# Where the second token tile's transposes stand when a sub-layer is entered, in a hybrid encoder

## The edit

In a feed-forward, the transposes of tile 1 are issued between the second and the third unit of tile 0 and no longer behind the third. Attention enters with v and q of tile 0, then the transposes of tile 1, then v and q of tile 1; before, only v was done by tile, and q for both tiles together. With that, ScalarE and VectorE split one more unit before the norm of tile 1 that precedes attention.

```diff
         def ahead_of_norm(s, t):
-            if t and s + 1 < len(subs) and subs[s + 1][0] in ("ssd", "conv"):
+            if t and s + 1 < len(subs) and subs[s + 1][0] in ("ssd", "conv", "attn"):
                 return last_unit[s] + 2
             return last_unit[s] + AHEAD_OF_NORM[subs[s][0]][t]
@@ head_units
                 if s == 0:
                     turn_x(s, 0)
+                between = subs[s][0] == "ffn"
                 for t in range(NT):
                     if s == 0 and t + 1 < NT:
                         turn_x(s, t + 1)
-                    if s and (t or not early_turn(s)):
+                    if s and (not between if t else not early_turn(s)):
                         turn_x(s, t)
                     for i, u in enumerate(us):
+                        if between and t == 0 and i == len(us) - 1:
+                            turn_x(s, 1)
                         banks[u] = project(u, [t], banks.get(u), arriving=(s, t) if i == 0 else None)
@@ attention, on TensorE
-                    head_units(s, [names[("v", 0)]])
+                    head_units(s, [names[("v", 0)], names[("q", 0)]])
...
                     banks = {}
-                    for what in "qk":
-                        project(names[(what, 0)], range(NT))
+                    project(names[("k", 0)], range(NT))
```

## What the kernel has to compute

```python
D_MODEL, SEQ, DEPTH, FFN_DIM = 1024, 256, 4, 4096

def layer_norm(x, g, b):
    mu = jnp.mean(x, axis=-1, keepdims=True)
    var = jnp.mean(jnp.square(x - mu), axis=-1, keepdims=True)
    return (x - mu) * lax.rsqrt(var + EPS) * g + b

def sq_relu_mlp(x, w_in, w_out):
    return jnp.square(jax.nn.relu(x @ w_in)) @ w_out

def reference(x, ...):
    alpha = (2.0 * DEPTH) ** 0.25
    for i in range(DEPTH):
        ...
            h = na_mixer(x, ...)      # (x @ w_qkv), windowed attention with a bias, (@ w_out)
        x = layer_norm(alpha * x + h, ln_mix_g[i], ln_mix_b[i])
        x = layer_norm(alpha * x + sq_relu_mlp(x, ffn_w_in[i], ffn_w_out[i]),
                       ln_ffn_g[i], ln_ffn_b[i])
    return x
```

## Baseline

| what | before |
|---|---|
| time, median of 3 (lowest to highest) | 1594.33 us (1593.66 to 1594.9) |
| the profiled execution: its time, its span | 1592.47 us, 1590.6 us |
| PE busy | 1470.5 us, 92% of the span |
| DVE busy | 997.9 us, 63% |
| ACT busy | 769.1 us, 48% |
| chain that ended last | PE 63%, DVE 21%, ACT 7%, issue 6% |
| w_high of one unit (ACT L1004), mean | 1900 ns |
| w_low of one unit (DVE L1364), mean | 2284 ns |

### One profiled run, no edit

How to read it: one execution, slowest core, us unless ns; L and a number is a source line. 1 busy time by engine, 2 the same in 40 slices (tenths; PEclk the granted TensorE clock), 3 DMA queues, 4 the chain that set the end, 5 groups by cost and what they waited for, 6 DMA issues and landing times.

```text
span 1590.6 us, 24788 instructions
## 1 busy us (share of the span) xinstructions
PE 1470.5 (92%) x9837; PEld 1357.3 (85%) x9837; DVE 997.9 (63%) x1227; ACT 769.1 (48%) x1103; POOL 212.5 (13%) x245
## 2 busy tenths in 40 slices
PE   6879997799999999999999999999779998699996
PEld 6779987699989989999899789998779998599995
DVE  4768877555557566455754465556778788565455
ACT  3667675244433334444355434442576776244441
POOL 1122322152230000000000000000012241100000
PEclk9889998899999999999999999999889999799998
DMA  7645643266675544655553236555745464245551
GB/s 228 195 152 154 218 159 133 77 183 219 180 235 169 186 159 159 212 187 187 184 164 128 80 133 211 178 194 161 210 140 186 160 194 151 80 145 177 208 195 44
DMA packets 198193, 266.98 MB, mean 168 GB/s; under 512 B 11768, under 2 KB 167824, under 8 KB 198080
## 3 DMA queue, kind: packets, MB, share of 16 engines
q1 hardware_dynamic: 188032, 237.53, 45.3%
q0 software_dynamic: 9200, 27.55, 5.8%
q10 hardware_dynamic: 848, 0.32, 0.1%
HBM read 264.19 MB, written 1.18 MB: 167 GB/s over the span
## 4 chain that ended last, share of the span: by engine, by line
PE 63%; DVE 21%; ACT 7%; issue 6%; POOL 2%; DMA 1%; SPq 0%; DVEq 0%; ACTq 0%; POOLq 0%
PE acc L557 28%; PE y L681 26%; DVE w_low L1364 6%; DVE conv L1496 6%; PE acc L570 4%; ACT w_high L1004 2%; POOL small L459 1%; DVE E L1526 1%; ACT square L1140 1%; PE y L570 1%; DVE E L1536 1%; DMA raw<-in_ssd_w_in 1%; POOL small L460 1%; DVE gate L1578 1%; DVE E L1565 1%
## 5 line engine op out<-in xcount | busy, mean ns | idle before, releaser
L557 PE MATMUL acc<-xT,w_high 128*128 128x256 f32 (+1 forms) x3392 | 625.2, 286 | 2.7 <-DVE xT L1428 1.1
L1364 DVE TENSOR_TENSOR w_low<-raw,w_high 128x2048 fp32r<-128x2048 f32 (+1 forms) x226 | 514.5, 2284 | 110.1 <-ACT w_high L1004 82.0
L557 PEld LDWEIGHTS acc<-xT,w_high 128*128 128x128 f32 x3392 | 538.8, 195 | 7.8 <-issue 3.5
L1004 ACT ACTIVATE w_high<-raw 128x2048 fp32r<-128x2048 f32 (+1 forms) x226 | 428.6, 1900 | 223.4 <-PE y L681 82.8
L557 PE MATMUL acc<-xT,w_low 128*128 128x256 f32 (+1 forms) x1696 | 483.5, 285 | 0.0
L681 PE MATMUL y<-w_high,opT 128*128 128x512 f32 x1408 | 403.4, 396 | 5.6 <-DVE opT L1516 3.9
L557 PEld LDWEIGHTS acc<-xT,w_low 128*128 128x128 f32 x1696 | 329.5, 194 | 0.0
L681 PEld LDWEIGHTS y<-w_high,opT 128*128 128x128 f32 x1408 | 264.1, 191 | 58.9 <-issue 7.0
L681 PE MATMUL y<-w_low,opT 128*128 128x512 f32 x704 | 226.3, 395 | 0.0
L1383 DVE TENSOR_TENSOR opT<-conv,opT 128x512 fp32r<-128x512 f32 x56 | 38.8, 693 | 267.4 <-issue 236.8
L570 PE MATMUL acc<-w_high,xT 128*128 128x256 f32 (+1 forms) x960 | 188.0, 297 | 14.7 <-DVE xT L1428 9.3
(11 more groups left out here) (182 smaller groups left out, 1188.6 us busy)
## 6 DMA issues: line engine op xcount, KB each, us to landing
raw<-in_ffn_w_in SPq DMA_DIRECT2D x128, 512.0 KB, 4.6
raw<-in_ffn_w_out SPq DMA_DIRECT2D x128, 512.0 KB, 4.4
raw<-in_ssd_w_in SPq DMA_DIRECT2D x96, 512.0 KB, 5.1
E<-cumsum_dram POOLq DMA_DIRECT2D x32, 512.0 KB, 6.2
raw<-in_ssd_w_out SPq DMA_DIRECT2D x32, 512.0 KB, 4.4
raw<-in_sc_w_in SPq DMA_DIRECT2D x24, 512.0 KB, 4.7
raw<-in_na_w_qkv SPq DMA_DIRECT2D x24, 512.0 KB, 4.6
raw<-in_sc_w_out SPq DMA_DIRECT2D x8, 512.0 KB, 4.4
```

The source lines that it names most:

```text
L557: mm = nc.tensor.matmul(bank[:, c * SEQ:(c + 1) * SEQ][:, span], w[:, col:col + P], xT[:, k, low, span], start=(k == 0 and part == 0), sto ...
L1004: nc.scalar.activation(w_high[:, u % SPLIT, 0:k * c], raw[:, u % RAW, 0:k * c], ACT.Copy).then_inc(w_high_done, 1)
L1364: V.tensor_tensor(w_low[:, u % SPLIT, 0:k * c], raw[:, u % RAW, 0:k * c], f(w_high[:, u % SPLIT, 0:k * c]), ALU.subtract).then_inc(w_low_d ...
```

## Timing with the edit

The kernel now needs 0.63% more time.

| what | before | after |
|---|---|---|
| time, median (lowest to highest, runs) | 1594.24 us (1593.66 to 1594.9, 4) | 1604.09 us (1603.68 to 1605.66, 4) |
| the profiled execution: its time, its span | 1592.47, 1590.6 us | 1604.29, 1602.4 us |
| PE waiting for the normed tokens ahead of `turn_x`, in total | 4.5 us | 13.8 us |
| PE waiting for xT ahead of L570 | 9.3 us | 5.1 us |

The ratio is 1.0063, 95% interval [1.0046, 1.0081]: the change costs 9.9 us.

A forecast was written before the change was run, and what follows sets the result against it. TensorE was taken to bound the kernel, with waits at sub-layer entries running through tile 1's norm on VectorE. Losses of 6.0 + 1.2 + 2.2 = 9.4 us gave 1603.7 us; the forecast was 1603.5 us, range 1600.3 to 1607.5.

The forecast's parts named there:

- this mechanism: Feed-forward entries: tile 1 is asked for 2.88 us earlier, the norm comes no sooner, TensorE idles about 2.9 us.
- Its rival: Tile 1's norm waits on something the new order releases: 1590 us; faster by over 0.2% was given chance 0.04.
- the size of a feed-forward entry: Second feed-forward entry: tile 1 starts at about 606.4, not 604.43, 2.0 us lost; first and fourth alike, 6.0 us together.
- The third entry: Third feed-forward entry: norm's first half ends 1.8 us into the third unit's place; 1.2 us lost.
- Attention: Attention entry: v, q and k end at about 801.8, before at 799.64; 2.2 us lost.
- 4.8 us more matmul time for q by tile: Attention entry: q by tile costs 10.67 us where q for both tiles costs half of 11.75.
- the norm arrive one weight split later: Attention entry: VectorE splits q first, so the norm's first half ends near 785.05, not at 781.57.
- the sum of 9.4 us: Whole kernel: 6.0 for three feed-forward entries, 1.2 for the third and 2.2 for attention, giving 1603.7 us.

## Review

### Why the forecast of a loss held, and what it missed

**Main cause.** In the feed-forwards TensorE now asks for tile 1 one unit before VectorE has normed it. VectorE's order is unchanged, so the norm comes no sooner; TensorE stands idle in front of the transposes (2.93 us at the second feed-forward entry), and the third unit of tile 0, which used to fill that time, is done afterwards. With the feed-forward part alone the kernel took 1605.89 us against 1593.02 us, and with the transposes one unit earlier still it took 1619.15 us and the wait was 5.8 us. The forecast named this mechanism, and 1603.5 us (1600.3 to 1607.5) against 1604.09 us measured (1594.24 us before). Its rival, that the norm itself waits on something that the new order releases, did not come true: at the second entry the norm's first half began 3.28 us later than before, exactly the lag brought along from the first entry.

**The step that failed: the size of a feed-forward entry.** The forecast gave 2.0 us each to feed-forward entries 1, 2 and 4 (entry 3 is the one behind attention) by letting the moved third unit take its usual 2.88 us. It took 3.83, 4.37 and 4.22 us, and the entries lost 3.2 to 3.3 us each. The missing term is the granted clock: after the idle time and the transposes it showed 0.51 and 0.63 in the two stretches of the third unit at entry 2, the low level of 1.2 GHz for most of it. At entries 1 and 4 it fell a little sooner, and the transposes took 1.78 and 1.48 us where they took 1.32 us at entry 2. With 22 otherwise useless matmuls put into the wait, the clock read 1.00 and the unit took 2.87 to 2.88 us at those three entries, with the same splits and transfers beside it. The Trainium skill, page "TensorE: Matmul & The Clock Gate", Part 1, section "What's actually happening", says that the engine's clock is throttled by default and that activity releases it; this case's trace agrees, with 0.51 after 2.93 us of idleness and 1.00 where the same wait was filled. The Trainium skill, the same page, "Part 4: PE-mode transpose", adds that transposes do not count as activity as matmuls do; no run here shows that, since eight transposes stood in both kernels.

**The third entry.** There the normed tile comes in the middle of the third unit's old place, and the forecast gave it 1.2 us; it lost 1.0 us, its third unit ran in 2.88 us with the clock at 1.00. That the usual length fitted here was luck in part: a wait of 1.61 us left the clock alone in both traces of the whole change, but with the feed-forward part alone, in its two traces, the wait was 1.78 and 1.81 us and the unit took 4.00 and 3.95 us, and with the waits at the other entries filled it was 1.69 us and the unit took 4.17 us.

**Attention.** The forecast set 4.8 us more matmul time for q by tile against waits that go, and had the norm arrive one weight split later; it gave 2.2 us lost by the end of k. The trace has 2.4 us, and TensorE, done with q of tile 0 at 792.44 us, found tile 1 normed (the norm's last step began at 790.71 us). The attention part alone cost 3.9 us (1596.96 against 1593.02 us; by the interval, 0.5 to 5.3 us).

**What the sum did not hold.** Past its entry, attention gave 2.9 us back. Two stretches at the low clock, near 880 and 905 us in the kernel before (0.57 over 880 to 884 us), are gone in the changed kernel: a `w_out` half there (12 matmuls of attention's output product) took 2.98 us and not 4.58. In the traces of either part alone both stretches are there. On one chip the whole change took 1605.87 us and the feed-forward part alone 1605.75 us, so beside the feed-forward part the attention part cost nothing that the runs can show; what its entry costs came back in these stretches and at the third feed-forward entry. The tail of the last SSD, however, ran longer at a low clock (36 matmuls in 11.28 us, 9.81 before), 1.4 us lost. So it was luck in part that the sum of 9.4 us came near the measured 9.9 us: 3.8 us too little at three entries (9.8 us and not 6.0) and the 1.4 us of the last SSD stood against the 2.9 us not foreseen in attention. With these three the sum is 11.7 us, and the two profiled spans differ by 11.8 us; the medians differ by less, and the profiled run of the kernel before, at 1592.47 us, was faster than all of its four timed ones.

**Open.** Why the clock stays up at the end of attention in the whole change was not found. The wait ahead of the first stretch is the same, 1.69 us before the change and after it. The new order of attention is not needed for it: with the feed-forward part alone and its waits filled, the same half took 2.97 us behind the same 1.69 us, while the later one took 4.47 us. And only one or two traces of each kernel stand behind this, while the mean granted clock of the 20 timed runs of the kernel before went from 0.959 to 0.966, so the time at the low level differs between runs of one kernel as well.

### What to carry to other kernels

Asking for data earlier helps only if they are there: first read when the producer ends, and place the request so that the units in front of it just fill the time until then. Here, at the second feed-forward entry, three units filled it to within 0.1 us, and a unit of 2.88 us moved behind the request cost 3.2 to 3.3 us. Count an idle gap on TensorE of the length seen here (2.93 us) twice, for its own time and for the matmuls behind it at half the clock, and measure parts together as well as alone: of 3.9 us for one part nothing could be measured beside the other.

### What was not expected of the hardware

- After an idle gap of 2.93 us and 1.3 us of transposes the granted clock was 0.51, and 24 matmuls took 3.8 to 4.4 us where they take 2.88 us; a gap of 0.84 us behind the same transposes, before the change, left it at 1.00.
- Filling the gap with matmuls whose result nobody reads kept the clock up and won back 4.3 us in the median, at 1.0 to 1.5 us per entry in the trace; four of its ten runs were 7 us and more above the others, for which no trace was taken.
- Low stretches at the end of attention were there in some kernels and not in others whose work and wait (1.69 us) just ahead of them are the same.
